# Where the queries and keys of three attention stages are turned: TensorE, or DMA transposes on SyncE's queue

## The chip, the cores and the metric

One Trainium2 chip, eight NeuronCores (two dies: cores 0 to 3 and 4 to 7). Every core runs the same program on one element of the batch of eight, 2048 tokens of width 1024, with no exchange between cores. The metric is the time on the device in microseconds (us) of the slowest core. Each core has five engines with a queue of instructions each: TensorE (PE, matmuls), VectorE (DVE), ScalarE (ACT), GpSimd (POOL) and SyncE (SP, which here only issues DMAs). They meet through semaphores.

## The reference, cut to what matters

One layer of a hybrid encoder: a state-space branch and an attention branch, both gated, mixed, projected and added to the input.

```python
h = rms_norm(x, norm_w)
u_a, z_a, q, k, v, z_b, g = split(h @ w_in)
q = q.reshape(bsz, L, 3, 8, 64)            # 3 patterns, 8 heads
k = k.reshape(bsz, L, 8, 64); v = v.reshape(bsz, L, 8, 64)
q = rope_partial(rms_norm(q, q_norm_w), pos)   # first 16 of 64 channels are rotated
k = rope_partial(rms_norm(k, k_norm_w), pos)
for p, (window, dilation) in enumerate(((128, 1), (512, 4), (2048, 16))):
    o, lse = dilated_band_attention(q[:, :, p], k, v, window, dilation)
...
attn = softmax over the three patterns' lse, times their outputs
y_b = (attn * silu(z_b)) @ w_proj_attn
y_s = bidir_s5(u_a, ...)                   # two linear scans over 2048 tokens
y_a = (glu(gelu(y_s)) * silu(z_a)) @ w_proj_ssm
x = x + (sigmoid(g_a) * y_a + sigmoid(g_b) * y_b) @ w_out
```

A query sees 128 neighbours on each side of its pattern's stride, so scores are banded blocks. Scores need queries and keys with the 64 channels on the partitions, while projection, norm and rotation have tokens there: between the two, every block of 128 tokens is turned.

## The kernel before, in words

Each engine has a program of its own, written out by hand, and every dependency is a semaphore count. Nothing is reordered by a planner: an engine does its instructions in the order in which they are written, and one that waits holds all that is behind it.

The program has four parts. From 0 to 105 us tokens are normalised, turned and projected; to 195 us the inputs of the state-space branch are made. From 195.5 to about 500 us four **attention stages** follow, one for each pair of heads (`hp` 0 to 3), while POOL runs the scan of the state-space branch from 195 to 503.7 us. The last part, to 816 us, is matmuls with weights, where TensorE is nearly full.

An attention stage has 20 steps `t`. `GLIST` (L71) gives each step a group of scores: four of kind C (dilation 16, step 0 to 3), then for each of four blocks of 512 queries the kinds A, B (dilation 1) and E, F (dilation 4). TensorE makes the scores of a step in PSUM (`scores`, L883), ScalarE takes their exponential (L1273), VectorE multiplies that by the band mask, and TensorE multiplies it with the values (`products`, L895). After each F, ScalarE makes the denominators (L1243) and VectorE copies numerators.

Stages 0 to 2 also prepare the next pair of heads, `hp+1`, in 16 blocks of 128 tokens, spread over the steps:

- TensorE projects block i at step i (`proj`, L730: three query patterns and the key, each for two heads, 512 columns in PSUM), the values at steps 0 to 3 (`values`, L745).
- ScalarE squares block i (L1103); VectorE sums the squares, rotates (`rotate`, L1357) and at step i + 1 multiplies by the reciprocal norm (`normalise`, L1374) into `qbf`, a ring of four blocks of 128 tokens by 8 × 64 channels in bf16; it then counts the semaphore `qn`.
- TensorE turns block i at step i + 2 (`turn`, L760): four matmuls with the identity into PSUM bank 3, one for each of the three query patterns and one for the key.
- ScalarE copies them at step i + 3 into `QKT[hp % 2]` (`qk_evac`, L1121): three query blocks at L1126, the key block at L1128 with the scale `kw`, the norm weights of query and key multiplied together, one number for each channel. `QKT` is double-buffered over head pairs: 128 partitions (two heads of 64 channels) × 4 × 2048 tokens.
- SyncE stores the projected values to DRAM (`vtok`) as they come, and when all are stored loads them again in the token order of the two dilations (`v_orders`, L410: eight loads at L428, eight at L432); then it loads the next pair's projection weights `WA` (`load_WA`, L434), once TensorE is done with the ones before.

The first pair's 16 blocks are turned by TensorE in the first part of the program.

The lines of TensorE's loop that set its order in a stage:

```python
for t in range(NG + 1):
    if t < NG:
        scores(hp, t)
    if hp < 3:
        if t < 16:
            proj(hp + 1, t)
        if t < 4:
            for i in range(4 * t, 4 * t + 4):
                values(hp + 1, i)
        if 2 <= t < 18:
            turn(16 * (hp + 1) + t - 2)
    ...
    if t >= 1 and GLIST[t - 1][0] in "BEF":
        products(hp, t - 1)
```

POOL's queue also issues, during the attention stages, DMAs from DRAM to DRAM that convert weights to bf16 (L524: `w_glu`, `w_out` and others) and the weights `wa_d` that `load_WA` reads.

Of the kernel before, what the change touches and what calls it, by code (L numbers as in the profile page):

```python
# [113 lines left out]
NCA = 4  # L114
# [45 lines left out]
def build():  # L160
# [211 lines left out]
    def sync_program():  # L372
# [37 lines left out]
        def v_orders(hp):  # L410

            va, tok = VN[hp % 2], vtok_d[hp]
            if hp == 1:
                Y.wait_ge(S("ga"), 16 - NCA)
                Y.wait_ge(S("ca"), NCA)
                for q in range(9, 16):
                    Y.wait_ge(*szb_stored(q))
            for q in range(4):
                Y.wait_ge(S("v_ev"), 4 * hp + q + 1)
                for h in range(2):  # L420
                    Y.dma_start(out=tok.rearrange("(j p) (h d) -> p h j d", p=128, h=2)[:, h, 4 * q:4 * q + 4, :],
                                in_=va[:, 0, h, 4 * q:4 * q + 4, :]).then_inc(S("d_vout"), 16)
            Y.wait_ge(S("d_vout"), 128 * (hp + 1))
            by4 = tok.rearrange("(j k r) (h d) -> r k h j d", j=4, r=4, h=2)
            by16 = tok.rearrange("(k r) (h d) -> k h r d", r=16, h=2)
            for h in range(2):
                for r in range(4):
                    Y.dma_start(out=va[:, 2, h, 4 * r:4 * r + 4, :],  # L428
                                in_=by16[:, h, 4 * r:4 * r + 4, :]).then_inc(S("d_vin"), 16)
            for h in range(2):  # L430
                for r in range(4):
                    Y.dma_start(out=va[:, 1, h, 4 * r:4 * r + 4, :], in_=by4[r, :, h]).then_inc(S("d_vin"), 16)  # L432

# [6 lines left out]
        v_orders(0)  # L440
# [7 lines left out]
        for hp in range(1, 4):  # L448
            v_orders(hp)
# [17 lines left out]
        Y.wait_ge(S("tr"), 64)  # L467
# [27 lines left out]
        for i in range(4):  # L495
# [3 lines left out]
            Y.dma_start(out=M.wg[n][:], in_=wg_d[i]).then_inc(S("d_wg%d" % n), 16)  # L499
# [15 lines left out]
    def gpsimd_program():  # L515
# [28 lines left out]
        G.memset(M.zst[:], 0.0).then_inc(S("zst"), 1)  # L544
# [111 lines left out]
        G.wait_ge(S("zst"), 1)  # L656
# [61 lines left out]
    def tensor_program():  # L718
# [57 lines left out]
        T.wait_ge(S("d_ll"), 64)  # L776
# [5 lines left out]
        ins.then_inc(S("ll_tr"), 1)  # L782
        x_tile(0)
        for i in range(1, LAG + 18):
            if i < 16:
                x_tile(i)
            if i == 3:
                T.wait_ge(S("d_bias"), 48)
                T.transpose(ps[1][:, 0:24], M.brow[:], identf[0:24, 0:24])
                T.transpose(ps[1][0:16, 32:64], M.drow[:], identf[0:32, 0:32]).then_inc(S("bias_tr"), 1)  # L790
            if i in (4, 5):
# [5 lines left out]
                ins.then_inc(S("b_tr"), 1)  # L797
            if LAG <= i < LAG + 16:
                if i == LAG:
# [4 lines left out]
                    T.transpose(ps[3][:, 0:2], M.wrow[:], identf[0:2, 0:2]).then_inc(S("w_tr"), 1)  # L804
# [118 lines left out]
        def k_group(u):  # L923
            if u >= 2:
                T.wait_ge(S("kall"), u - 1)
            elif u == 0:
# [3 lines left out]
                T.wait_ge(S("qkt"), 64)  # L930
# [11 lines left out]
        def gate(n):  # L942

            if n == 0:
# [3 lines left out]
                T.wait_ge(S("qkt"), 64)  # L948
# [7 lines left out]
        for hp in range(4):  # L956
# [9 lines left out]
                    if 2 <= t < 18:  # L966
# [716 lines left out]
```

## Time and profile before

| what | before |
|---|---|
| median of three runs | 819.24 us |
| the three runs | 819.24, 826.0, 819.0 us |
| profiled execution, span of the slowest of 8 cores | 816.2 us (the cores: 803.8 to 816.2 us) |
| PE busy | 703.9 us (86%) |
| DVE busy | 522.3 us (64%) |
| ACT busy | 412.7 us (51%) |
| POOL busy | 430.6 us (53%) |
| stage 0 / 1 / 2 / 3 of attention begins at | 195.5 / 276.2 / 353.0 / 428 us |

The span is the time from the first to the last instruction of the core shown (core 0). The profile gives no other time of its execution; what starts and ends a run outside its span is in the times of the runs only. Busy shares are over the whole span: the parts of the program have different limits, so a share says little about one stage.

### The profile page before, as it was taken

The numbers are of one execution on the slowest core, as the hardware profiler recorded it, in microseconds if no ns is written. First come the engines' busy times: TensorE is split into PE (matmuls) and PEld (weight loads), VectorE is DVE, ScalarE is ACT, GpSimd is POOL, SyncE is SP. The second block draws the span as 40 slices with busy tenths as digits, with TensorE's granted clock in tenths as the row PEclk, the third lists the DMA queues.
The fourth block names the chain that finished last, engine by engine and source line by source line (L and its number), as shares of the span: only waits on it lengthen the run. The fifth ranks groups of instructions, "written<-read, shape, count | busy, mean of one in ns | idle before, by whom it ended". The sixth has DMA issues, their size and how long they took to land.

```text
span 816.2 us, 18457 instructions; the slowest of 8 cores (803.8 to 816.2 us)
## 1 busy us (share of the span) xinstructions
PE 703.9 (86%) x5785; PEld 401.0 (49%) x5785; DVE 522.3 (64%) x921; ACT 412.7 (51%) x842; POOL 430.6 (53%) x813
## 2 busy tenths in 40 slices
PE   1546799899898899799878987999998998998986
PEld 1424556544555556565554555656443443444432
DVE  2479869896799679858976978644733433342442
ACT  4488665775678467847864455626421220220220
POOL 0089999988999999999997775000000000000000
PEclk9999999999999699999999999978999999999999
DMA  6957636861754577647914292236902402304204
GB/s 166 230 176 133 98 33 95 210 107 38 101 71 85 80 110 101 122 64 103 122 53 157 78 181 66 65 106 190 364 2 74 132 1 82 126 0 129 78 1 154
DMA packets 108663, 87.45 MB, mean 107 GB/s; under 512 B 78336, under 2 KB 93016, under 8 KB 106712
## 3 DMA queue, kind: packets, MB, share of 16 engines
q1 hardware_dynamic: 80088, 65.27, 29.4%
q0 software_dynamic: 25504, 16.52, 16.8%
q10 hardware_dynamic: 2976, 4.49, 1.7%
q8 instruction: 48, 0.79, 0.4%
q14 instruction: 47, 0.39, 0.2%
HBM read 83.66 MB, written 33.54 MB: 144 GB/s over the span
## 4 chain that ended last, share of the span: by engine, by line
PE 71%; DVE 9%; ACT 7%; issue 6%; DMA 4%; SPq 2%; ACTq 1%; DVEq 0%
PE ps L317 70%; ACT PT L1273 2%; DVE xnb L1348 2%; DMA WAf<-w_in 1%; DMA ldt<-ssm_log_dt 1%; SPq L376 1%; DVE ps L1342 1%; ACT rden L1251 1%; ACT rden L1250 1%; DVE qbf L1342 1%; SPq L392 1%; DVE nst L1355 1%; DMA out<-xres 1%; DMA zal<-za_d 1%; DVE PT L1342 1%
## 5 line engine op out<-in xcount | busy, mean ns | idle before, releaser
L317 PE MATMUL ps<-WA,xnT 128*128 128x128 bf16 (+1 forms) x1024 | 157.7, 308 | 21.2 <-DVE qbf L1342 15.2
L317 PEld LDWEIGHTS ps<-WA,xnT 128*128 128x128 bf16 x1024 | 78.1, 100 | 91.9 <-issue 43.7
L317 PE MATMUL ps<-xnT,wg 128*128 128x512 bf16 x512 | 115.7, 379 | 0.1
L1335 ACT ACTIVATE sga<-ps,bias 128x512 f32<-128x512 f32 x32 | 22.0, 687 | 135.8 <-PE ps L317 135.7
L1273 ACT ACTIVATE PT<-ps 128x1024 bf16<-128x1024 f32 (+2 forms) x64 | 61.2, 957 | 38.2 <-PE ps L317 38.2
L317 PEld LDWEIGHTS ps<-xnT,wg 128*128 128x128 bf16 x512 | 50.1, 98 | 60.7 <-issue 0.6
L527 POOL TENSOR_TENSOR PRD<-M,NEWR 128x128 f32<-128x128 f32 x127 | 66.6, 524 | 5.9 <-POOL NEWR L527 0.4
L317 PE MATMUL ps<-QKT 64*128 64x128 bf16 (+3 forms) x624 | 49.7, 286 | 20.0 <-ACT PT L1273 16.3
L1342 DVE TENSOR_TENSOR PT<-PT,s_band 128x1024 bf16<-128x1024 bf16 (+2 forms) x64 | 52.4, 819 | 22.5 <-ACT PT L1273 21.6
L317 PE MATMUL ps<-wo,mixT 128*128 128x512 bf16 x256 | 55.9, 379 | 10.8 <-DVE mixT L1342 10.8
L527 POOL TENSOR_TENSOR SUM<-PRD,SX 128x64 f32<-128x64 f32 x128 | 58.7, 459 | 5.8
L1342 DVE TENSOR_TENSOR m<-ps,sga 128x512 f32<-128x512 f32 x32 | 22.1, 691 | 56.4 <-ACT sga L1335 56.4
L317 PE MATMUL ps<-PT,VA 128*128 128x64 bf16 (+3 forms) x496 | 52.3, 271 | 6.7 <-DVE PT L1342 6.7
L1342 DVE TENSOR_TENSOR xres<-xres,ps 128x512 f32<-128x512 f32 x32 | 21.3, 686 | 53.8 <-DMA xres<-x 32.3
L1103 ACT ACTIVATE sq<-ps 128x512 f32<-128x512 f32 x64 | 38.2, 597 | 24.9 <-PE ps L317 24.5
L1342 DVE TENSOR_TENSOR qbf<-ps,nst 128x512 bf16<-128x512 f32 x64 | 43.7, 684 | 9.0 <-ACT nst L1115 7.0
L527 POOL TENSOR_TENSOR NEWR<-SUM,PRD 128x64 f32<-128x64 f32 x128 | 45.8, 358 | 6.3 <-POOL SUM L527 1.6
L1355 DVE TENSOR_REDUCE nst<-sq 128x8 f32<-128x512 f32 x64 | 43.4, 678 | 8.4 <-ACT sq L1103 7.8
L527 POOL TENSOR_TENSOR SX<-SUE,PRE 128x64 bf16<-128x64 f32 x88 | 48.1, 547 | 0.2 <-POOL NEWR L527 0.2
L1342 DVE TENSOR_TENSOR ps<-rp 128x128 f32<-128x128 f32 x64 | 42.3, 661 | 6.7
L317 PEld LDWEIGHTS ps<-wo,mixT 128*128 128x128 bf16 x256 | 24.7, 98 | 42.0 <-issue 12.7
L317 PEld LDWEIGHTS ps<-PT,VA 128*128 128x128 bf16 x496 | 38.5, 119 | 10.0 <-issue 8.0
(195 smaller groups left out, 1516.6 us busy)
## 6 DMA issues: line engine op xcount, KB each, us to landing
xin<-x SPq DMA_DIRECT2D x16, 512.0 KB, 9.3
xres<-x SPq DMA_DIRECT2D x16, 512.0 KB, 4.2
out<-xres SPq DMA_DIRECT2D x16, 512.0 KB, 4.8
VA<-vtok SPq DMA_DIRECT2D x64, 64.0 KB, 4.1
wg_d<-w_in POOLq DMA_DIRECT2D x4, 1024.0 KB, 10.8
za_d<-zas ACTq DMA_DIRECT2D x16, 256.0 KB, 2.5
zal<-za_d SPq DMA_DIRECT2D x16, 256.0 KB, 4.5
wg<-wg_d SPq DMA_DIRECT2D x4, 1024.0 KB, 16.4
```

The lines of the kernel that those rows point to most:

```text
L317: return T.matmul(out, lhsT, rhs, start=start, stop=stop, skip_group_check=True)
L376: Y.dma_start(out=M.xin[i % 4][:], in_=dr["x"][128 * i:128 * (i + 1), :]).then_inc(S("d_x%d" % (i % 4)), 16)
L392: Y.dma_start(out=M.wqk[:, k, :], in_=dr[nm].unsqueeze(0).broadcast_to([128, 64])).then_inc(S("d_wqk"), 16)
L527: return G.tensor_tensor(out=out, in0=in0, in1=in1, op=op)
L1103: A.activation(out=M.sq[n % 2][:], in_=ps[proj_bank(n)][:].rearrange("p (b d) -> p b d", b=8), func=AF.Square).then_inc(S("sq"), 1)
L1250: A.activation(out=M.rden[0:64, :], in_=ps[6][64:128, :], func=AF.Ln).then_inc(S("rden"), 1)
L1251: A.activation(out=M.rden[64:128, :], in_=ps[7][0:64, :], func=AF.Ln).then_inc(S("rden"), 1)
L1273: A.activation(out=score_cols(kind, i, probs(hp, t)), in_=score_cols(kind, i, psum[:, 4:6, :]), func=AF.Exp, scale=0.125).then_inc(S("exp" ...
L1335: A.activation(out=M.sga[n % 2][:], in_=pt[:], func=AF.Sigmoid, bias=M.bgate[:, k:k + 1]).then_inc(S(kind), 1)
L1342: return V.tensor_tensor(out=out, in0=in0, in1=in1, op=op)
L1348: V.scalar_tensor_tensor(out=M.xnb[i % 3][:], in0=M.xin[i % 4][:], scalar=M.stat[:, i, 3:4], in1=M.normw[:], op0=ALU.mult, op1=ALU.mult).t ...
L1355: V.tensor_reduce(out=M.nst[n % 4][:, 0, :], in_=M.sq[n % 2][:], op=ALU.add, axis=AX.X).then_inc(S("nst_red"), 1)
```

## The change

In stages 0 to 2, the 48 turns of the later head pairs are made by SyncE: `dma_start_transpose` reads one block of `qbf` (128 tokens × 512 channels, bf16, 128 KB) and writes it turned into the block's place in `QKT`. TensorE's turns and ScalarE's `qk_evac` remain for the first pair only. The turn i stands on SyncE's queue in order of i; the value stores and loads of the same stage are now spread between the turns (two stores ahead of each of turns 0 to 3, four loads behind each of turns 6 to 9), and `load_WA` follows the last turn. `normalise` waits for the transpose that last read its ring place (semaphores `d_tr0` to `d_tr3`). Since a transpose can't scale, VectorE multiplies the keys by `kw` in place (`scale_keys`, 128 × 1024 in bf16, after the mask at step 12 and again at step 19), and TensorE's first scores of a stage wait for both.

To make room for new semaphores, some were merged: the small transposes of the first part count in one (`par_tr`), a load of the first part joins `d_ll`, the gate weights use two counts (`d_wg0`, `d_wg1`), and POOL's zero state is counted as one of its steps. Waits on the old turn's counts (`qkt`, `tr`) behind the stages are gone or replaced by waits on `d_tr`.

```diff
-        def v_orders(hp):
+        def v_store(hp, q):
 ...
+        def turn(n):
+
+            hp, i = divmod(n, 16)
+            Y.wait_ge(S("qn"), n + 1)
+            Y.dma_start_transpose(out=M.QKT[hp % 2][:, :, 128 * i:128 * (i + 1)],
+                                  in_=M.qbf[n % 4][:].rearrange("p b d -> p (b d)")).then_inc(S("d_tr%d" % (n % 4)), 16)
 ...
+            for i in range(16):
+                if i < 4:
+                    v_store(hp, i)
+                turn(16 * hp + i)
+                if 6 <= i < 10:
+                    v_load(hp, i - 6)
             if hp < 3:
                 load_WA(hp + 1)
 ...
+            if hp and g == 0:
+                T.wait_ge(S("kscale"), 2 * hp)
 ...
-                    if 2 <= t < 18:
-                        turn(16 * (hp + 1) + t - 2)
 ...
-                if hp < 3 and 3 <= t < 19:
-                    qk_evac(16 * (hp + 1) + t - 3)
 ...
-            if n >= 4:
+            if 4 <= n < 20:
                 V.wait_ge(S("tr"), n - 3)
+            elif n >= 20:
+                V.wait_ge(S("d_tr%d" % (n % 4)), 16 * (n // 4 - 4))
 ...
+        def scale_keys(hp, half):
+
+            for k in range(4):
+                V.wait_ge(S("d_tr%d" % k), 64 * (hp - 1) + 32 * (half + 1))
+            keys = M.QKT[hp % 2][:, 3, 1024 * half:1024 * half + 1024]
+            V.tensor_scalar(out=keys, in0=keys, scalar1=M.kw[:], scalar2=None, op0=ALU.mult).then_inc(S("kscale"), 1)
 ...
+                if hp < 3 and t in (12, 19):
+                    scale_keys(hp + 1, t // 19)
 ...
-            Y.dma_start(out=M.wg[n][:], in_=wg_d[i]).then_inc(S("d_wg%d" % n), 16)
+            Y.dma_start(out=M.wg[n][:], in_=wg_d[i]).then_inc(S("d_wg%d" % (n % 2)), 16)
-        G.memset(M.zst[:], 0.0).then_inc(S("zst"), 1)
+        step(G.memset(M.zst[:], 0.0))
```

The change moves instructions on three engines. First SyncE's queue in the last of the three stages, before, from the last value stores on (`VA_69` is the value buffer, `vtok` its copy in DRAM, `wza` the weights after the stage):

```order
L421 DMA vtok<-VA_69 128x4x64 [waits v_ev]
L421 DMA vtok<-VA_69 128x4x64
L428 DMA VA_69<-vtok 128x4x64 [waits d_vout]
L428 DMA VA_69<-vtok 128x4x64 x7
L432 DMA VA_69<-vtok 128x4x64 x8
L466 DMA wza<-wza_d 128x4096 [waits pq,v_mm]
```

And the same queue now, from turn 6 on (`QKT_67` is the buffer of the next pair's turned blocks, `qbf_73` to `qbf_76` the ring of token blocks):

```order
L437 DMA_TRANSPOSE QKT_67<-qbf_75 128x4x128 [waits qn]
L428 DMA VA_69<-vtok 128x4x64 [waits d_vout]
L428 DMA VA_69<-vtok 128x4x64 x3
L437 DMA_TRANSPOSE QKT_67<-qbf_76 128x4x128 [waits qn]
L428 DMA VA_69<-vtok 128x4x64 x4
L437 DMA_TRANSPOSE QKT_67<-qbf_73 128x4x128 [waits qn]
L431 DMA VA_69<-vtok 128x4x64 x4
L437 DMA_TRANSPOSE QKT_67<-qbf_74 128x4x128 [waits qn]
L431 DMA VA_69<-vtok 128x4x64 x4
L437 DMA_TRANSPOSE QKT_67<-qbf_75 128x4x128 [waits qn]
```

The loads, which stood together behind the stores, now stand in fours between turns, and each turn waits for its block (`qn`). A turn that waits holds the loads behind it, and turn 7 (the third row) is issued behind four loads. In the two stages before, the load of `WA` follows turn 15 in the same way.

VectorE's queue in the last of the three stages, around the mask of step 12, now (`PT` holds the exponentials, `nst` the norms, `rp` a rotation's products):

```order
L1368 TENSOR_REDUCE nst_56<-sq_72 128x8 [waits sq,nst_ln]
L1355 TENSOR_TENSOR rp_48<-ps,s_rope 128x192 [waits sq,rope]
L1355 TENSOR_TENSOR rp_48<-ps,s_rope 128x64
L1355 TENSOR_TENSOR ps<-rp_48 128x8x16 [waits rp]
L1355 TENSOR_TENSOR PT_80<-PT_80,s_band 128x1024 [waits exp]
L1403 TENSOR_SCALAR QKT_67<-QKT_67,kw 128x1024 [waits d_tr0,d_tr1,d_tr2,d_tr3]
L1355 TENSOR_TENSOR qbf_76<-ps,nst_56 128x512 [waits nst_rs,rope,d_tr3]
L1619 COPY num<-ps 64x512 [waits pv,fin]
L1619 COPY num<-ps 64x512
```

The product over the keys (L1403) is new, between the mask and the normalisation of that step; it waits for the transposes of all four ring places. The normalisation behind it waits for a transpose (`d_tr3`) where it waited for TensorE's turn.

TensorE's queue at step 2 of a stage, as a difference:

```order
 L317 MATMUL ps<-WA,xnT 128x128 [waits v_ev]
 L317 MATMUL ps<-WA,xnT 128x128 x31
-L317 MATMUL ps<-s_ident,qbf_73 128x128 [waits qn,qkt]
-L317 MATMUL ps<-s_ident,qbf_73 128x128 x3
 L317 MATMUL ps<-QKT_66 128x128 [waits exp]
 L317 MATMUL ps<-QKT_66 128x128 x7
```

The four matmuls of the turn are gone between the values and the scores of the next step; the same holds at each of the 16 turns of a stage.

## Rows read from the trace of the kernel before

**Rows 1.** Busy by stretch: PE, PEld, DVE, ACT, POOL us (count), PEclk, DMA, GB/s.

```profile
276.20:352.90 76.70, 69.14 (x729) 43.97 (x728) 60.77 (x112) 53.72 (x116) 76.42 (x183) 0.94 0.67 101
298.60:346.00 47.40, 41.04 (x450) 25.69 (x449) 42.14 (x87) 39.50 (x90) 47.29 (x111) 1.00 0.73 117
277.30:298.60 21.30, 21.30 (x201) 13.07 (x200) 15.09 (x23) 11.23 (x23) 21.24 (x53) 0.91 0.60 79
```

**Rows 2.** VectorE's waits, 298.6 to 346 us: total us, times, longest.

```profile
DVE PT L1342 <- ACT PT L1273: 2.1, 2, 1.3
```

**Rows 3.** TensorE's waits over the three stages, 195.5 to 428 us.

```profile
PE ps L317 <- ACT PT L1273: 11.3, 9, 2.0
PE ps L317 <- DVE qbf L1342: 9.9, 7, 2.2
```

**Rows 4.** TensorE's timeline, head: start us, us, operation, [idle before].

```profile
292.42 0.39 PE L317 MATMUL ps<-s_ident,qbf 128*128 128x128 bf16 x4
292.74 1.15 PE L317 MATMUL ps<-QKT 64*128 64x128 bf16 x8
```

**Rows 5.** TensorE's timeline, tail of the first stage.

```profile
262.71 0.38 PE L317 MATMUL ps<-s_ident,qbf 128*128 128x128 bf16 x4 [1.86 <-DVE qbf L1342]
262.93 1.05 PE L317 MATMUL ps<-PT,VA 128*128 128x64 bf16 x12
...
265.50 0.58 PE L317 MATMUL ps<-s_ident,qbf 128*128 128x128 bf16 x4 [1.23 <-DVE qbf L1342]
```

**Rows 6.** Operations on tile QKT: ns min/median/max, first and last start us.

```profile
L1126 ACT ACTIVATE QKT<-ps x64: 472/485/493, 69.6 to 420.6; 128x384 bf16<-128x384 f32 x64
```

**Rows 7.** ScalarE's timeline, tail of the first stage.

```profile
264.07 0.36 ACT L1128 ACTIVATE QKT<-ps,kw 128x128 bf16<-128x128 f32 x1
264.46 0.59 ACT L1250 ACTIVATE rden<-ps 64x512 f32<-64x512 f32 x1
```

**Rows 8.** VectorE's timeline at two masks, then their group on the page.

```profile
261.04 0.80 DVE L1342 TENSOR_TENSOR PT<-PT,s_band 128x1024 bf16<-128x1024 bf16 x1
...
272.74 1.94 DVE L1342 TENSOR_TENSOR PT<-PT,s_band 128x768 bf16<-128x768 bf16 x1 [3.01 <-ACT PT L1273]
...
L1342 DVE TENSOR_TENSOR PT<-PT,s_band 128x1024 bf16<-128x1024 bf16 (+2 forms) x64 | 52.4, 819 | 22.5 <-ACT PT L1273 21.6
```

**Rows 9.** SyncE's timeline, value loads of the third stage, and their landing.

```profile
377.53 4.21 SPq L428 DMA_DIRECT2D VA<-vtok  x8
381.79 23.68 SPq L432 DMA_DIRECT2D VA<-vtok  x8
...
DMA to landing us min/median/max: 2.2/4.7/20.8
```

**Rows 10.** POOL's conversions by tile; the page's landing of w_out.

```profile
L524 POOL DMA_DIRECT2D wo_d<-w_out x1: 835/835/835, 381.7 to 381.7; - x1
...
wo_d<-w_out POOLq DMA_DIRECT2D x1, 2048.0 KB, 23.2
...
L524 POOL DMA_DIRECT2D wglu_d<-w_glu x1: 712/712/712, 266.6 to 266.6; - x1
```

**Rows 11.** VectorE's timeline, third stage: block 6 normalised, mask of step 12.

```profile
385.06 0.69 DVE L1342 TENSOR_TENSOR qbf<-ps,nst 128x512 bf16<-128x512 f32 x1
...
402.24 0.79 DVE L1342 TENSOR_TENSOR PT<-PT,s_band 128x1024 bf16<-128x1024 bf16 x1 [0.27 <-ACT PT L1273]
```

**Rows 12.** WA's landing; VectorE's last block, second stage; TensorE's next projection.

```profile
DMA to landing us min/median/max: 5.5/6.7/7.2
...
342.69 0.69 DVE L1342 TENSOR_TENSOR qbf<-ps,nst 128x512 bf16<-128x512 f32 x1
...
354.05 3.69 PE L317 MATMUL ps<-WA,xnT 128*128 128x512 bf16 x40
```

**Rows 13.** Timelines: POOL's last scan step, VectorE's copy of its states.

```profile
503.41 0.32 POOL L527 TENSOR_TENSOR NEWR<-SUM,PRD 128x64 f32<-128x64 f32 x1
...
511.40 0.42 DVE L1537 CAST SX<-NEWR 128x256 bf16<-128x256 f32 x1
```

More of the change, by code:

```diff
@@ L408, in sync_program, with v_load @@
             Y.dma_start(out=t[:], in_=dr[nm]).then_inc(S("d_band"), 16)
-        def v_orders(hp):
+        def v_store(hp, q):
             va, tok = VN[hp % 2], vtok_d[hp]
[L413 to L423, printed above, removed]
+            Y.wait_ge(S("v_ev"), 4 * hp + q + 1)
+            for h in range(2):
+                Y.dma_start(out=tok.rearrange("(j p) (h d) -> p h j d", p=128, h=2)[:, h, 4 * q:4 * q + 4, :],
+                            in_=va[:, 0, h, 4 * q:4 * q + 4, :]).then_inc(S("d_vout"), 16)
+        def v_load(hp, part):
+            va, tok = VN[hp % 2], vtok_d[hp]
+            if part == 0:
+                Y.wait_ge(S("d_vout"), 128 * (hp + 1))
             by4 = tok.rearrange("(j k r) (h d) -> r k h j d", j=4, r=4, h=2)
             by16 = tok.rearrange("(k r) (h d) -> k h r d", r=16, h=2)
-            for h in range(2):
-                for r in range(4):
+            h = part % 2
+            for r in range(4):
+                if part < 2:
                     Y.dma_start(out=va[:, 2, h, 4 * r:4 * r + 4, :],
                                 in_=by16[:, h, 4 * r:4 * r + 4, :]).then_inc(S("d_vin"), 16)
-            for h in range(2):
-                for r in range(4):
+                else:
                     Y.dma_start(out=va[:, 1, h, 4 * r:4 * r + 4, :], in_=by4[r, :, h]).then_inc(S("d_vin"), 16)
+        def turn(n):
[3 more added lines that the diff above has]
+                                  in_=M.qbf[n % 4][:].rearrange("p b d -> p (b d)")).then_inc(S("d_tr%d" % (n % 4)), 16)
         def load_WA(hp):
@@ L438, in load_WA @@
             Y.dma_start(out=M.WA[:], in_=wa_d[hp - 1]).then_inc(S("d_waq"), 16)
-        v_orders(0)
+        for q in range(4):
+            v_store(0, q)
+        for part in range(4):
+            v_load(0, part)
         load_WA(1)
@@ L448, in sync_program @@
         for hp in range(1, 4):
-            v_orders(hp)
+            if hp == 1:
+                Y.wait_ge(S("ga"), 16 - NCA)
+                Y.wait_ge(S("ca"), NCA)
+                for q in range(9, 16):
+                    Y.wait_ge(*szb_stored(q))
+            for i in range(16):
[4 more added lines that the diff above has]
+                    v_load(hp, i - 6)
             if hp < 3:
@@ L774, in state_input @@
             ins.then_inc(S("u_mm"), 1)
-        T.wait_ge(S("d_ll"), 64)
+        T.wait_ge(S("d_ll"), 80)
         T.wait_ge(S("dt_exp"), 1)
@@ L789, in tensor_program @@
                 T.transpose(ps[1][:, 0:24], M.brow[:], identf[0:24, 0:24])
-                T.transpose(ps[1][0:16, 32:64], M.drow[:], identf[0:32, 0:32]).then_inc(S("bias_tr"), 1)
+                T.transpose(ps[1][0:16, 32:64], M.drow[:], identf[0:32, 0:32]).then_inc(S("par_tr"), 1)
             if i in (4, 5):
@@ L803, in tensor_program @@
                     T.wait_ge(S("d_wqk"), 112)
-                    T.transpose(ps[3][:, 0:2], M.wrow[:], identf[0:2, 0:2]).then_inc(S("w_tr"), 1)
+                    T.transpose(ps[3][:, 0:2], M.wrow[:], identf[0:2, 0:2]).then_inc(S("par_tr"), 1)
                 T.wait_ge(S("x_evA"), i - LAG + 1)
@@ L1576, in vector_program @@
                 if hp == 3 and t == 0:
-                    V.wait_ge(S("tr"), 64)
+                    for k in range(4):
+                        V.wait_ge(S("d_tr%d" % k), 192)
                     tt(M.Dm[:], identf[0:16, 0:16].unsqueeze(1).broadcast_to([16, 32, 16]),
```

22 lines of the change are left out of this document (9 added, 13 removed).

## Prediction

> **What bounds the kernel now.** I read the per-stretch busy times first, because the change touches three of the attention stages alone, then the waits of VectorE and TensorE inside them, then single rows. An attention stage takes 76.7 us and is not one stretch but three [rows 1]. In its head (steps 0 to 4, projections and values) TensorE never idles: 21.30 busy of 21.30. In its middle (steps 5 to 16) VectorE is the engine without room: its only wait of size over 47.4 us is 2.1 us for exponentials [rows 2], the rest of what looks idle being gaps between its own dependent instructions. TensorE has 41.04 us of work there and ScalarE 39.50 [rows 1]. In the tail (steps 17 to 20) nobody is full; scores, exponential and mask follow each other. So ScalarE, from which the change takes most, bounds no stretch. Over all three stages TensorE waits 11.3 us for exponentials and 9.9 us for normalised tokens [rows 3]: that is what relief could return at best, and most of the second lies behind VectorE.
>
> **What is removed.** 48 turns: four matmuls on TensorE and two copies on ScalarE each. On TensorE a turn takes 0.32 us from its first matmul to the next instruction in the head [rows 4] and 0.22 in the tail [rows 5]: 48 × 0.22 = 10.6 us of work. On ScalarE it is 0.485 and 0.36 us [rows 6, 7], with the overlap of the two 0.85 at most, 41 us of work. What of it lies on the path, per stage:
> - Head: the turns of steps 2 and 3 stand on the full engine, 2 × 0.32 = 0.64 us gained. The turn of step 4 falls where VectorE takes over, and I count none.
> - Middle: VectorE sets the pace, so TensorE's turns return nothing. The copies stand ahead of ScalarE's exponentials, and of VectorE's 2.1 us of waits for these [rows 2] I take a quarter as theirs: 0.5 gained (bounds 0 and 2.1).
> - Tail: the turn holds TensorE until 262.71, then products start at 262.93 [rows 5], while their mask was ready at 261.04 + 0.80 = 261.84 [rows 8]: up to 0.9 us earlier. ScalarE's denominators start at 264.46, as the key copy ends at 264.07 + 0.36 [rows 7]. They would then wait for those products; I take 0.5 gained (bounds 0 and 0.9). Late next is the exponential after them.
>
> **What is added on VectorE.** Two multiplications a stage over 128×1024 keys. No row shows this operation on this shape; the nearest is the mask product over 128×1024 with two bf16 inputs, 0.819 us on average [rows 8]. One input less cannot cost more than that row's worst neighbour, 1.94 us [rows 8], nor less than nothing; I take 0.5. The first (step 12) stands in the full middle and costs its 0.5. The second (step 19) follows the last mask, 272.74 + 1.94, and runs beside the 1.3 us of products that TensorE does before it needs scaled keys: hidden, unless the keys have not landed. Sum per stage so far: −0.64 − 0.5 − 0.5 + 0.5 = −1.1 us; three stages, −3.4 us.
>
> **What is added on SyncE's queue.** 48 transposes of 128 KB stand between the value stores and loads, each waiting for one token block. Behind a waiting transpose stand value loads, and at the end of a stage the next weights (WA). Nothing in the trace shows the price of a transpose. The nearest row is the value load, 64 KB, issued in 4.21 / 8 = 0.53 us and landing after a median of 4.7 us [rows 9]; I take twice the bytes, so about 1.1 us of queue, and about 5 us to land. A ring place is written again four steps later: the middle's 12 steps take 47.4 us [rows 1], so four take 15.8, and less the normalisation and the mask a block has some 14 us. The key products want it no sooner, so this is hidden in the first two stages. Two places are not covered:
> - Third stage, step 8. SyncE's loads are not evenly fast. Once POOL issues the conversion of w_out at 381.7 (23.2 us to landing) [rows 10], eight value loads take 23.68 us to issue, and one lands only after 20.8 us [rows 9]. Before, that harms nobody, as these loads are wanted a stage later. Now the block normalised at 385.06 [rows 11] is followed by four such loads and then by transpose 7, which the key product of step 12, after the mask at 402.24 + 0.79 = 403.0 [rows 11], waits for. If the four loads move no faster than those did, transpose 7 lands when the conversion ends, 381.7 + 23.2 = 404.9, plus some 2 us (the shortest landing is 2.2 [rows 9]): 407, a wait of 4.0 us on the full engine (bounds 0, as on a core whose loads meet the conversion later, and 8).
> - The next WA load moves behind the last transpose. In the second stage the last block is ready at 342.69 + 0.69 = 343.4; 1.1 us for the transpose and 6.7 to 7.2 to land [rows 12] give 351.2 to 351.7 against a need at 354.05 less the gain of 1.1. Hidden by about one microsecond, with a conversion beside it; I count 0.5 us (bounds 0 and 3).
>
> The other edits (shared counters of the early transposes and gate weights, the zero state counted as a step) cost nothing: each shared count ends with a load or matmul that the same engine wants in the next instruction anyway.
>
> **Sum.** −3.4 + 4.0 + 0.5 = +1.1 us against the profiled execution, whose span is 816.2 us. The median of the three runs is 819.24, 3.0 us more, and the two others are 819.0 and 826.0; I put the profiled execution at that median. Forecast: 819.2 + 1.1 = 820.3, said as 820.
>
> A rule of the Trainium skill speaks against the change: "VectorE: DVE Perf Modes", section "The three transpose paths", puts a 128×128 bf16 transpose at 390 ns on TensorE and 1309 ns on the DMA crossbar. Four of these in a row would be an estimated 5.2 us a turn; sixteen with 24 other issues then need 16 × 5.2 + 12.7 = 96 us in a stage of 76.7, and the kernel would take 819 + 3 × 19 = 877 us. No run here shows it yet, and the TensorE row agrees only in that a turn there is cheaper (0.22 us for four, pipelined).
>
> **Rivals.**
> - A, the queue becomes the bound: transposes go one at a time, each holding SyncE's queue until it has landed. With the value load's 4.7 us [rows 9] a stage needs 16 × 4.7 + 24 × 0.53 = 87.9 us, 11.2 more than 76.7: 819 + 34 = 853 us. It decides from (76.7 − 12.7) / 16 = 4.0 us a transpose. For it: a transpose has twice a load's bytes. Against: loads overlap today, eight in 4.21 us. The rule on the crossbar above would make this one worse.
> - B, transposes pass the conversions as slowly as the slowest value load, 20.8 us [rows 9], without holding the queue. In the third stage four blocks then come every 20.8 instead of some 14 us while the conversion lasts, 23.2 × 6.8 / 15.8 = 10 us lost instead of 4. At the end of the first stage the last block is ready at 265.50 [rows 5], just before the conversion of w_glu is issued at 266.6 [rows 10]; landing at 286 it holds back the key product of 274.7 by 11 us. 819.2 − 3.4 + 10 + 11 + 0.5 = 837 us. It decides where a landing exceeds 9.2 us at a stage's end. For it: the loads of the third stage. Against: those were issued many at once. "DMA: Bandwidth & Descriptors", section "Queues, rings and completion order" of the Trainium skill says that a DMA engine takes turns between queues packet by packet, by which a transfer in narrow packets loses to one in wide packets, as in this rival; rows 9 agree with it for value loads.
> - C, faster: the waits of rows 3 go, with the 10.6 us of turns, up to 32 us in all. POOL's scan does not move with this, and caps it: its last state ends at 503.41 + 0.32, and VectorE takes it up at 511.40 [rows 13], 7.7 us later. TensorE has older states to go on with meanwhile, for which I take another 1.3: 819.2 − 9 = 810 us. For it: ScalarE loses 41 us. Against: VectorE's full middle, which gets work added.
>
> **Chances.** Forecast 0.59, A 0.12, B 0.18, C 0.11. A measurement of this kernel tells about 1% from no change, 811.0 to 827.4. The forecast's bounds, with the gain at nothing and 11.0 us of delays, or at 9 us and no delay, are 810 to 830, nearly all within that 1%. Faster 0.10, within 1% 0.60, slower 0.30. To leave out no more than 2 in 10 the range takes in B and not A: 811 to 839.
>
> **What would show it.** Right, if VectorE's middle keeps its length and TensorE's waits there grow; if ScalarE has some 41 us less with no shorter middle; if the one long wait of the third stage is VectorE's at the key product, ending in a DMA. Wrong, if transposes land after more than 9 us outside a conversion, if SyncE's queue is still issuing transposes when step 19 comes, if TensorE waits for WA, or if VectorE's stretched operations get shorter as ScalarE and TensorE leave.

## The result, and the profile after

The changed kernel takes **836.8 us** (median of five runs, 831.8 to 848.9) where the kernel before takes 819.2 (817.3 to 826.0): the ratio is 1.019, with a 95% interval of 1.014 to 1.025. It is slower, by about 2%. Two of the five runs fell in a slower state of the chip, which the ratio leaves out and the median does not. The profiled execution spans 830.7 us on its slowest core; it is the fastest of the five, and what the others lose beyond it stands in no trace.

The page of the changed kernel: span, busy times, and the chain that ended last by engine (share of the span).

```profile
span 830.7 us, 17961 instructions; the slowest of 8 cores (808.4 to 830.7 us)
PE 697.5 (84%) x5593; PEld 388.3 (47%) x5593; DVE 525.1 (63%) x927; ACT 382.3 (46%) x746; POOL 429.3 (52%) x813
PE 61%; DMA 12%; DVE 8%; issue 7%; ACT 6%; SPq 4%; ACTq 0%; DVEq 0%
```

ScalarE is 30 us lighter and TensorE 6 us, as the change intends. But DMA now holds 12% of the chain that sets the end, where it held 4%, and the cores have drifted apart: 808 to 831 us, where they lay between 804 and 816.

The time is that of the slowest of eight cores, so I read the stages core by core: the time from the first exponential of a stage (ScalarE, on `PW`) to that of the next. Medians and maxima over the eight cores, in us; the runs below are explained with the experiments.

| kernel | stage 0, median / max | stage 1 | stage 2 |
|---|---|---|---|
| before | 80.8 / 83.6 | 76.3 / 76.8 | 75.1 / 76.5 |
| changed | 77.8 / 79.6 | 73.5 / 86.9 | 81.7 / 83.9 |
| e1_wo | 77.4 / 78.7 | 75.6 / 82.0 | 74.5 / 77.1 |
| e2_conv | 77.2 / 79.1 | 72.4 / 76.0 | 72.3 / 73.3 |
| e3_bconv (of before) | 78.4 / 81.7 | 75.3 / 77.0 | 74.8 / 75.0 |
| e4_ring6 | 77.6 / 79.3 | 74.9 / 85.3 | 76.8 / 81.3 |
| e5_all | 81.6 / 87.0 | 81.9 / 90.7 | 74.5 / 76.0 |
| e11_scan | 74.6 / 76.3 | 86.7 / 92.9 | 76.6 / 79.1 |
| e14_wo_ring6 | 78.1 / 79.3 | 73.7 / 88.6 | 73.9 / 75.1 |
| e10_bscan (of before) | 76.4 / 78.0 | 74.8 / 75.7 | 74.8 / 76.5 |
| e12_rows | 77.8 / 79.3 | 74.4 / 79.8 | 76.4 / 80.3 |
| e13_cols | 78.6 / 79.3 | 74.9 / 85.8 | 77.3 / 79.3 |

(Stage 0 is the prediction's "first stage", stage 2 its "third".) Where nothing was in the way, stages got shorter by some 3 us. Stage 2 got longer on every core, and stage 1 by 10 us on two cores, 0 and 3. Core 3, the slowest, against itself before (815.8 us): it begins stage 0 1.3 us later, gains 1.9 there, loses 9.7 in stage 1 and 8.8 in stage 2, is level in stage 3 up to the last exponential and gains 3.0 after it: 1.3 − 1.9 + 9.7 + 8.8 − 3.0 = 14.9 = 830.7 − 815.8.

**Where stage 2 loses.** Core 3's timelines of POOL, SyncE and VectorE (start, us, operation, idle time before): the conversion that answers to [rows 10], the queue of [rows 9], and the normalisation of the same block, number 6, as in [rows 11].

```profile
383.20 0.83 POOL L542 DMA_DIRECT2D wo_d<-w_out  x1
...
383.87 1.19 SPq L437 DMA_TRANSPOSE QKT<-qbf  x1
386.35 1.41 SPq L415 DMA_DIRECT2D vtok<-VA  x2
387.86 20.20 SPq L437 DMA_TRANSPOSE QKT<-qbf  x4
408.15 2.16 SPq L428 DMA_DIRECT2D VA<-vtok  x4
...
404.09 0.69 DVE L1355 TENSOR_TENSOR qbf<-ps,nst 128x512 bf16<-128x512 f32 x1 [7.97 <-DMA QKT<-qbf]
```

The transposes of this stage by tile: ns to issue and us to landing, each min/median/max.

```profile
L437 SPq DMA_TRANSPOSE QKT<-qbf x16: 1174/1186/14221, 374.2 to 436.9; - x16
...
DMA to landing us min/median/max: 2.4/3.1/20.1
```

And what was in flight there (the DMA view of 384 to 410 us: by queue, packets, MB and share of the 16 engines; by issue, count, KB and median us to landing):

```profile
q0 software_dynamic: 1040, 2.10, 64.0%
q1 hardware_dynamic: 4676, 0.90, 29.2%
...
wo_d<-w_out POOLq DMA_DIRECT2D x1, 2048.0 KB, 23.1
...
vtok<-VA SPq DMA_DIRECT2D x2, 64.0 KB, 20.1
QKT<-qbf SPq DMA_TRANSPOSE x5, 5.8
```

A transpose takes 1.18 us to issue and lands after 2.4 us at the least and 3.1 at the median of this stage. The conversion of w_out is issued at 383.20 and lands 23.1 us later, at 406.3. The transpose of block 2, issued right behind it at 383.87, lands 20.1 us later, at 404.0; the next one, which took 14.2 us to issue, and the value stores between them land at 406.5 to 407.4. On five of the eight cores the first transpose that SyncE issues into the unbroken conversion lands within 3 us of the conversion's end. On cores 2, 4 and 6 one that is issued within 1.5 us of the conversion's own issue lands after 10.8 to 14.1 us, 7 to 11 us before that end, and the next within 3 us of it. On core 3 VectorE stands 7.97 us, until 404.09, at the normalisation of block 6, which needs the ring place of block 2, and with VectorE everything stands.

**Where stage 1 loses, on cores 0 and 3.** Core 3's timelines again: TensorE's first projections of this stage and of the next, VectorE's normalisation and key product, SyncE's load of WA.

```profile
280.40 6.27 PE L317 MATMUL ps<-WA,xnT 128*128 128x512 bf16 x40 [3.49 <-DMA WA<-wa_d]
...
342.79 0.69 DVE L1355 TENSOR_TENSOR qbf<-ps,nst 128x512 bf16<-128x512 f32 x1 [2.39 <-DMA QKT<-qbf]
...
353.57 0.42 SPq L444 DMA_DIRECT2D WA<-wa_d  x1
361.58 0.76 DVE L1403 TENSOR_SCALAR QKT<-QKT,kw 128x1024 bf16<-128x1024 bf16 x1 [2.49 <-DMA QKT<-qbf]
...
364.81 5.08 PE L317 MATMUL ps<-WA,xnT 128*128 128x512 bf16 x40 [1.16 <-DMA WA<-wa_d]
```

The longest landing of a transpose in this stage is 12.4 us, about as long as one gate weight's conversion takes (12.9 us, median of the page's four). Three transposes of core 3 land late with a conversion: issued at 295.82, 330.73 and 348.29 they land at 307.0, 342.7 and 360.6, beside the conversion of w_proj_attn (294.87 to 306.5) and those of two gate weights (329.65 to 342.4, 347.75 to 361.0). Here no single wait is large: 3.5 for WA at the start, 2.4 and 2.5 at two places, and steps in between that follow late. On core 1 transposes also land after up to 10.4 us in this stage, but no engine waits for one, and it loses nothing. There WA was issued at 334.43, 19 us earlier than on core 3, and 12 us earlier counted from the begin of the stage.

### The profile page after: what moved, and what is told of

The parts are those of the page before. It is cut to its first block, busy times and chain, and to the rows that moved or that the text cites. A ratio compares the mean times of both kernels' runs of the same rounds, so it can differ in the third digit from the quotient of the medians.

```text
span 830.7 us, 17961 instructions; the slowest of 8 cores (808.4 to 830.7 us)
## 1 busy us (share of the span) xinstructions
PE 697.5 (84%) x5593; PEld 388.3 (47%) x5593; DVE 525.1 (63%) x927; ACT 382.3 (46%) x746; POOL 429.3 (52%) x813
## 4 chain that ended last, share of the span: by engine, by line
PE 61%; DMA 12%; DVE 8%; issue 7%; ACT 6%; SPq 4%; ACTq 0%; DVEq 0%
PE ps L317 61%; DMA QKT<-qbf 4%; DMA WA<-wa_d 3%; DMA wg<-wg_d 2%; DMA xin<-x 1%; DVE qbf L1355 1%; DVE nst L1368 1%; DMA ldt<-ssm_log_dt 1%; SPq L428 1%; SPq L437 1%; ACT PT L1286 1%; DVE xnb L1361 1%; ACT junk L1095 1%; ACT nst L1123 1%; SPq L392 1%
## 5 line engine op out<-in xcount | busy, mean ns | idle before, releaser
L317 PE MATMUL ps<-WA,xnT 128*128 128x128 bf16 (+1 forms) x1024 | 162.4, 313 | 29.4 <-DVE qbf L1355 19.9
L317 PEld LDWEIGHTS ps<-WA,xnT 128*128 128x128 bf16 x1024 | 79.3, 101 | 102.6 <-issue 56.6
L317 PE MATMUL ps<-wo,mixT 128*128 128x512 bf16 x256 | 57.6, 387 | 10.9 <-DVE mixT L1355 10.9
L545 POOL TENSOR_TENSOR PRD<-M,NEWR 128x128 f32<-128x128 f32 x127 | 63.4, 499 | 5.6
L545 POOL TENSOR_TENSOR NEWR<-SUM,PRD 128x64 f32<-128x64 f32 x128 | 49.6, 387 | 20.0 <-DVE SX L1355 13.8
L1355 DVE TENSOR_TENSOR PT<-PT,s_band 128x1024 bf16<-128x1024 bf16 (+2 forms) x64 | 49.8, 780 | 15.8 <-ACT PT L1286 15.3
L1355 DVE TENSOR_TENSOR qbf<-ps,nst 128x512 bf16<-128x512 f32 x64 | 43.7, 683 | 19.3 <-DMA QKT<-qbf 10.4
L1355 DVE TENSOR_TENSOR ps<-rp 128x128 f32<-128x128 f32 x64 | 45.8, 716 | 6.7
L317 PEld LDWEIGHTS ps<-QKT 64*128 64x128 bf16 x624 | 25.5, 117 | 47.3 <-issue 42.1
## 6 DMA issues: line engine op xcount, KB each, us to landing
wg_d<-w_in POOLq DMA_DIRECT2D x4, 1024.0 KB, 12.9
```

Source lines behind the costliest of these rows:

```text
L317: return T.matmul(out, lhsT, rhs, start=start, stop=stop, skip_group_check=True)
L545: return G.tensor_tensor(out=out, in0=in0, in1=in1, op=op)
L1355: return V.tensor_tensor(out=out, in0=in0, in1=in1, op=op)
```

## Experiments

My theory T from these traces: transposes themselves are quick; those that meet one of POOL's conversions land late, and the ring of four token blocks turns that into a stop of VectorE. Rivals: the queue or the transposes are slow whatever POOL does (Q), or moving a conversion only moves the harm (L).

**e1_wo: w_out's conversion behind the last transpose.**

```diff
-            if k == 71:
-                rows(wo_d, "w_out", "c_late")
+            if k == 92:
+                rows(wo_d, "w_out", "c_wa1")
```
(with the waits for it moved to the load that uses it)

> The changed kernel, but POOL issues the conversion of w_out after scan step 92 (some 435 us, behind the last transpose) and not after step 71 (380 us). Theory T (transposes that meet a conversion land late, and the ring of four token blocks then stops VectorE's normalisation): VectorE's waits for a transpose in the third stage, 8.0 us on core 3, are gone on all cores, that stage takes 73 to 75 us and not 77 to 84, and the whole is 837 - 8 = 829 us. Rival Q (SyncE's queue or the transposes themselves are slow, whatever POOL does): waits and time stay, 837 us. Rival L (the conversion does the same harm where it now stands, to the last stage's loads): the third stage is shorter and the fourth or the last part as much longer, 837 us.

Measured: 827.5 us, ratio 1.006 (1.003 to 1.009). Stage 2 takes 74.5 us at the median, where it took 81.7; VectorE waits for no transpose in it on any core. This is T's number, and Q falls. L is not excluded for a part: the stages gained, but the kernel is still 6 us above the 821.6 of the kernel before, run beside it ("What stays open" says where that lies).

**e2_conv and e3_bconv: the four gate weights' conversions moved as well, in the changed kernel and in the one before.**

```diff
-            if k in (43, 50, 57, 64):
+            if k in (96, 100, 104, 108):
```
(and w_out after step 92)

> The changed kernel, but the four conversions of gate weights (308 to 366 us) and that of w_out are all issued after scan steps 92 to 108, behind the last transpose. Theory T: beside the 8 us of the third stage, the 10 us that cores 0 and 3 lose in the second stage are gone, no transpose lands after more than 8 us, the three stages take some 73 us each, about 3 less than before the change; the whole is 819 - 6 = 813 us, or up to 819 if POOL's scan caps it. Rival Q: 837 us. Rival L: the last part waits for gate weights or stage four for its loads, 825 us or more.

> The kernel before the change, with the same five conversions moved as in the run before. Theory T: nobody in the kernel before waits for what these conversions delay (the value loads are wanted a stage later), so the time stays, 819 us within 3. Rival: the conversions disturb every kernel alike, then this one is 3 to 8 us faster than 819 and what the moved conversions give back to the changed kernel is not owed to its transposes.

Measured: 844.1 us (1.026, interval 1.023 to 1.029) and 843.7 us (1.024, 1.022 to 1.027). Rival L is right on the whole time, and my expectation for the kernel before missed by 25 us. The reason is in POOL's waits from 405 to 530 us on core 3 of each (total us, times, longest). Of e2_conv:

```profile
POOL wg_d L536 <- issue: 25.9, 1, 25.9
```

Of e3_bconv:

```profile
POOL wg_d L518 <- issue: 35.2, 1, 35.2
```

I had put five conversions some 8 us apart. POOL stands at an issue for 26 to 35 us, its scan with it, and stage 3 waits for the scan's states. Cores 0 and 3 did get back their 10 us of stage 1, which takes 76.0 us at most, though transposes still land there after up to 12.7 us, as two other conversions stay in that stage. Stage 2, however, these two kernels show undisturbed. In e2_conv's stage 2 the transposes of core 3 look so (tile view, 365 to 440 us):

```profile
L437 SPq DMA_TRANSPOSE QKT<-qbf x13: 1174/1176/1702, 367.0 to 408.1; - x13
...
DMA to landing us min/median/max: 2.4/2.5/3.4
```

Beside 20.1 us in the changed kernel the longest landing is 3.4 (4.2 on the eight cores). Without conversions nothing is late, and stage 2 takes 72.2 us in the mean of eight cores against 74.9 in e3_bconv: the change gains **2.6 us** in a stage where nothing collides. ScalarE's first exponentials of stages 2 and 3 on core 3 (its timeline), in e3_bconv 430.70 − 355.93 = 74.8 us apart:

```profile
355.93 1.01 ACT L1275 ACTIVATE PW<-ps 128x1024 bf16<-128x1024 f32 x1
...
430.70 1.01 ACT L1275 ACTIVATE PW<-ps 128x1024 bf16<-128x1024 f32 x1
```

In e2_conv 418.51 − 346.37 = 72.1:

```profile
346.37 1.01 ACT L1288 ACTIVATE PW<-ps 128x1024 bf16<-128x1024 f32 x1
...
418.51 1.01 ACT L1288 ACTIVATE PW<-ps 128x1024 bf16<-128x1024 f32 x1
```

**e4_ring6: six ring places instead of four.** Two more blocks lie in a part of HB[2] that is written later.

```diff
+    M.qbf += [sb("qbf%d" % (4 + i), HB_ + 8192 + a, ...) for i, a in enumerate((3072, 2048))]
-   in_=M.qbf[n % 4] ... S("d_tr%d" % (n % 4))
+   in_=M.qbf[i % 6] ... S(RING6[i % 6][0])
```

> The changed kernel with six places in the ring of token blocks and not four; conversions stay where they are. Theory T: transposes land as late as before (up to 20 us in the third stage), but a block has two more steps, some 7 us, before its place is wanted: VectorE's waits for a transpose fall from 8.0 us at the worst place to 1 to 3, the whole to 837 - 6 = 831 us. Rival Q (the queue can't keep up): the wait comes a step or two later and is as long, 837 us.

Measured: 830.7 us (1.0085, 1.005 to 1.012), as T expected of the time. Transposes are as late as before (up to 21.2 us on core 4), yet no normalisation waits for one on any core. The 1 to 3 us that I expected to be left are more, and at another place, the key product: core 4's VectorE in stage 1 (275 to 365 us):

```profile
DVE QKT L1416 <- DMA QKT<-qbf: 8.1, 1, 8.1
```

So the ring is the link between a late transpose and the stop. More places help until the keys are needed: the key product waits on six cores, for 0.2 to 8.1 us.

**e5_all: both edits, and WA loaded from ScalarE's queue at step 17.**

```diff
-            if hp < 3:
-                load_WA(hp + 1)
+                if hp < 2 and t == 17:                # ScalarE's program
+                    A.dma_start(out=M.WA[:], in_=wa_d[hp + 1]).then_inc(S("d_waq"), 16)
```

> The changed kernel with three edits: w_out's conversion behind the last transpose, six ring places, and the load of WA issued by ScalarE at step 17, past SyncE's waiting transposes. Theory T with the scan as a cap (POOL's scan ends some 309 us after stage 0 begins, whatever the stages do, and the last part follows it): VectorE's normalisation waits for no transpose, TensorE at most 1 us for WA, stages 1 and 2 take 72 to 74 us on all cores, and yet the whole is 819 to 823 us, level with the kernel before. Rival (the stages set the end): three stages of 2.7 us less give 819 - 8 = 811 us.

Measured: 833.3 us (1.014, 1.009 to 1.019). Missed. TensorE waits for WA nowhere, but VectorE waits for keys on every core. The longest wait is core 5's, at the end of stage 1 (waits, 268 to 368 us), then what the load of WA did to the last transpose of stage 0, on core 3 (tile views of `QKT` and `WA`):

```profile
DVE QKT L1420 <- DMA QKT<-qbf: 17.6, 3, 14.2
...
L446 SPq DMA_TRANSPOSE QKT<-qbf x1: 1182/1182/1182, 259.7 to 259.7; - x1
DMA to landing us min/median/max: 8.6/8.6/8.6
...
L1308 ACTq DMA_DIRECT2D WA<-wa_d x1: 358/358/358, 259.7 to 259.7; - x1
DMA to landing us min/median/max: 8.2/8.2/8.2
```

The load (1.28 MB) now runs beside the last transposes. On core 3 the two are issued together and land at 268.0 and 268.3; in e14_wo_ring6, with the load behind, the last transpose of stage 0 lands after 2.4 us on every core. Core 5's 14.2 us are another matter: its last transposes land with a gate weight's conversion, at 361.1, when WA had long landed (348.6). The place of the load behind the transposes was right; I had made another long transfer for them to meet.

**e14_wo_ring6: the same without the move of WA.** The edits are those of e1_wo and e4_ring6.

> The changed kernel with the two edits that each helped: w_out's conversion behind the last transpose (e1_wo, 827.5 us) and six ring places (e4_ring6, 830.7); WA stays on SyncE's queue. Theory T: VectorE's normalisation waits for no transpose, what is left are waits of scale_keys and for WA where the gate weights' conversions run late in the second stage (0 to 6 us on some cores), and the scan holds the rest: 821 to 825 us, level with the kernel before within 0.5%. Rival (the two edits remove the same waits, so the second adds nothing to the first): 827 us.

Measured: 827.2 us (1.0067, 1.003 to 1.010). The rival's number: the ring adds nothing to e1_wo in the time. Against e5_all, which differs in WA alone, it is 6 us faster. Seven cores lose nothing in stages 1 and 2 (71.6 to 75.8 us each), but core 4's stage 1 takes 88.6, and it is the slowest core. VectorE's waits on core 4, 275 to 370 us, and on a core without losses, core 1, 410 to 520 us:

```profile
DVE QKT L1418 <- DMA QKT<-qbf: 10.3, 1, 10.3
...
DVE SX L1574 <- POOL NEWR L555: 11.5, 6, 2.9
```

Core 4's keys met the gate weights' conversions. Core 1 has its gain, and hands it back behind stage 2, where VectorE waits for POOL's scan.

**e10_bscan and e11_scan: is the scan a cap?** POOL makes the even states for one group of 32 only, in the kernel before and in e1_wo.

```diff
-                gt(pre[:], M.M8[:], both, ALU.mult)
+                gt(pre[:, 0:1], M.M8[:, 0:1], both[:, 0:1], ALU.mult)
```
(and the two additions behind it alike)

> The kernel before the change with a lighter scan: POOL makes the even states for one group of 32 only (part of the result is left out), so that its scan can't be late. Theory (scan as a cap): cores that end their stages early no longer wait for POOL; the time falls to what the stages allow, 812 to 816 us. Rival (no cap): 819 us, unchanged.

> The changed kernel with w_out's conversion behind the last transpose, as in e1_wo (827.5 us), and the same lighter scan as in e10_bscan. Theory (the stages gain 2.7 us each where no transpose is late, and the scan hides it): without the scan's hold this one is 806 to 813 us, at or below e10_bscan. Rival (the loss of e1_wo against the kernel before has nothing to do with the scan): it stays 6 us above e10_bscan.

Measured: e10_bscan 817.2 us, ratio 0.995 (0.992 to 0.997) to the kernel before. That is some 4 us, but it does not show the scan as a cap. In the kernel before VectorE waits for a state of POOL's only on cores 5 and 7, for 3.5 and 4.5 us in all. And of the 5.1 us by which the spans of the eight cores shrink in the mean, 2.9 lie in stage 0 and 0.9 in stage 1, ahead of any such wait: the same 113 VectorE instructions of stage 0 take 62.4 us in sum where they took 68.9. A lighter POOL also shortened VectorE's work, and this experiment does not part the two. e11_scan takes 832.3 us (1.014, 1.008 to 1.019), 15 us above e10_bscan, and both expectations missed. A faster scan issues its conversions closer together: on core 3 of e11_scan from 283.45 to 313.95 three gate weights go out, where the changed kernel needs from 310.61 to 347.75. Stage 1 takes 86.7 us at the median, with VectorE waiting for transposes on every core (core 3, 265 to 356 us):

```profile
DVE qbf L1357 <- DMA QKT<-qbf: 15.3, 3, 10.6
```

Nothing of the attention was touched in it. That is T again, by a road I had not planned: the same conversions, denser, and the stage loses 11 us more than in e1_wo. What the changed kernel would do without a wait for the scan stays unmeasured.

**e12_rows and e13_cols: is it the width of the packets?** w_out's conversion in four DMAs, by rows (packets as wide as before) or by columns (a quarter of the width).

```diff
+            if k in (71, 74, 77, 80):
+                G.dma_start(out=wo_d[:, 2 * i:2 * i + 2, :], in_=dr["w_out"][256 * i:256 * i + 256, :]...)   # e12_rows
+                G.dma_start(out=wo_d[:, :, 256 * i:256 * i + 256], in_=dr["w_out"][:, 256 * i:...]...)       # e13_cols
```

> The changed kernel, w_out's conversion cut by rows into four DMAs after scan steps 71, 74, 77 and 80: the same bytes, packets as wide as before (2 KB). Theory P (on each DMA engine a transpose's 256-byte packets alternate with the conversion's packets, so the width of the latter sets how late a transpose lands): each piece delays as much as before while it lasts, a transpose lands after up to 10 us or more, the third stage takes 77 to 82 us and the whole 832 to 837 us. Rival S (the length of one unbroken conversion is what harms): gaps between pieces let transposes through, third stage 73 to 76, whole 828 us.

> As e12_rows, same steps and bytes, but cut by columns, so that its packets are 512 bytes wide. Theory P: a transpose lands after at most 8 us here, VectorE waits 0 to 2 us for one in the third stage, which takes 73 to 76 us; the whole is 828 us, as with w_out out of the way (e1_wo, 827.5). Rival B (bytes in flight matter, not their packets): as e12_rows.

Measured: 829.4 us (1.012, 1.006 to 1.018) and 833.1 us (1.015, 1.011 to 1.020). Core 0, 375 to 408 us, from the DMA view and the tile view: POOL's queue, the pieces' landing and that of the transposes. Of e12_rows:

```profile
q0 software_dynamic: 1051, 1.55, 32.5%
...
wo_d<-w_out POOLq DMA_DIRECT2D x3, 512.0 KB, 7.8
...
DMA to landing us min/median/max: 2.4/5.4/8.5
```

Of e13_cols:

```profile
q0 software_dynamic: 3120, 1.57, 41.2%
...
wo_d<-w_out POOLq DMA_DIRECT2D x4, 512.0 KB, 8.5
...
DMA to landing us min/median/max: 2.4/6.3/8.3
```

Three times the packets for the same bytes, and the transposes land alike (over the eight cores the longest landing in stage 2 is 8.5 to 10.6 us in e12_rows and 7.1 to 11.0 in e13_cols): theory P falls. Rival S holds: the longest landing follows the length of one unbroken DMA, 8.5 us beside pieces of 7.8 to 8.5, 20.1 beside 23.1 on core 3 of the changed kernel. This experiment's rival B, if it means the bytes in flight at once, is not told from S, as a shorter piece also has fewer of them. A ring of four blocks nearly has room for the short landing and not for the long one. Why e13_cols is 4 us slower than e12_rows stays open: in its profile stage 1 of cores 1 and 7 takes 85.8 and 84.4 us, where gate weights are converted in both kernels alike, but the slowest is core 2, which loses nothing there (75.3).

**e7_act and e9_wait: what the gain consists of.** On e2_conv, ScalarE's two copies are put back with nobody reading them (46 of 48 steps), or TensorE waits for each block where its turn stood.

```diff
+                    A.activation(out=M.spare[:, t % 2, 0:384], in_=ps[3][:, 0:384], func=AF.Copy)      # e7_act
+                    A.activation(out=M.spare[:, t % 2, 384:512], in_=ps[3][:, 384:512], func=AF.Copy, scale=M.kw[:])
+                    T.wait_ge(S("qn"), 16 * (hp + 1) + t - 1)                                         # e9_wait
```

> e2_conv (conversions out of the second and third stage, whose median is 72.3 us there against 75.0 in the kernel before with the same move) with ScalarE's two key and query copies put back at 46 of the 48 steps, reading bank 3 and writing to a spare place nobody reads. Only the stages' lengths count. Theory V (ScalarE bounds no stretch): 72.3 to 72.8 us. Rival A (the copies were ahead of the exponentials on the path): back to 74 to 75 us.

> e2_conv with TensorE waiting for each normalised block where its turn stood, but without the turn's matmuls. Only the lengths of the second and third stage count. Theory W (the turn's wait for VectorE's block held the scores and products behind it; that is the larger part of the gain): 73.5 to 74.5 us. Rival M (the matmuls' own time on TensorE is the gain, 16 x 0.22 to 0.32 us): 72.3 us, unchanged.

Each ran once (853.4 and 847.7 us in all, late for the same reason as e2_conv). I compare stage 2, where these runs show no wait for a DMA but one of 0.8 us for WA, on one core. Means over eight cores: e3_bconv 74.9, e2_conv 72.2, e7_act 73.0, e9_wait 71.6 us. The copies cost some 0.8 of the 2.6 us, not much more than the 0.6 by which e9_wait lies below e2_conv, and the wait for the block nothing. W falls. The remaining 1.8 us, with the price of VectorE's key product in it, should be the matmuls' own time on TensorE; that was not tried by itself, nor was the turn's second wait, for its bank to be copied (`qkt`). (In stage 1 e7_act lies at 76.0 at the median, above e3_bconv's 75.3, but there an engine waits for a transpose or for WA on seven of its cores.)

## Why the prediction was right or wrong

The measured 836.8 us lies within 811 to 839, near its upper end. The forecast itself, 820 and no change, is wrong. The time is that of rival B, 837, but that is partly luck: of its two delays the one in the third stage came and the one at the end of the first did not, while a delay in stage 1 on two cores, which it did not have, is about as large, and the stages gained more than it counted. Its 10 us is also too large by its own figures: four blocks every 20.8 us lose 23.2 × 6.8 / 20.8 = 7.6 us.

- **The gain per stage, −1.1 us.** The sign is right, the size is off: 2.6 where nothing collides. ScalarE's copies were worth some 0.8, near the 0.5 counted for the middle. The larger part is probably TensorE's, the remainder above. ScalarE's busy time fell by 30 us and not by 41, TensorE's by 6 and not by 10.6. In the head the median steps 2, 3 and 4, from one exponential of ScalarE to the next, lasted 5.1, 4.6 and 3.0 us in e3_bconv and 4.8, 4.1 and 2.4 in e2_conv: 1.4 us, where I had 0.64 and counted nothing for step 4. The sentence that ScalarE bounds no stretch was too hard, and so, it seems, was the one that the middle returns nothing on TensorE. [rows 3] gave the bound, 21.2 us over three stages; I took too little of it.
- **The key product, 0.5 us.** Right. The six of core 3 take 598 to 2261 ns with a median of 644, one of them stretched as the mask of [rows 8] was.
- **The price of a transpose, 1.1 us of queue and 5 to land.** Right for the queue (1.18); undisturbed landing is better, 2.4 to 4.2 (e2_conv, stage 2). Rival A falls with it: no stage is held by SyncE's queue in e2_conv. The Trainium skill's "VectorE: DVE Perf Modes", section "The three transpose paths", led to an estimated 5.2 us a turn; the row says 1.18 us of queue and 2.4 to landing, and the measurement decides.
- **Stage 2, +4.0 us.** The cause, w_out's conversion, is right; place and size are not. I had transpose 7 late behind four value loads, and VectorE's wait at the key product of step 12. In fact transposes were late from number 2 on (counted from 0), before any value load, and VectorE's wait, 8.0 us on core 3, is at the normalisation, for its place in the ring. The step that failed is "so this is hidden": I gave a block 14 us of room and let transposes land in 5, although [rows 9] held a landing of 20.8 us and [rows 10] a conversion of 23.2; the measured landing is 20.1. Taken together these rows were rival B, at 0.18.
- **Rival B's end of stage 0.** Did not happen. On every core the last transpose of that stage was issued before the conversion of w_glu, on core 3 at 267.66 against 268.91, and landed after 2.4 to 3.0 us. In its place came the conversions of w_proj_attn and of the gate weights in stage 1, which no rival named. Beside rival B the prediction cites the Trainium skill's "DMA: Bandwidth & Descriptors", section "Queues, rings and completion order", that a DMA engine takes turns between queues packet by packet, and concludes that a transfer in narrow packets loses. The width of the packets did not matter here (e12_rows, e13_cols); the length of one unbroken conversion did.
- **WA, +0.5 us.** Mis-sized: TensorE waits 0.4 to 4.6 us for it by core.
- **One core for eight.** The sum was made on core 0 of one execution. The delays fall differently on each core, and the slowest of eight sets the time: stage 1 is 2.8 us shorter at the median and 10 us longer at the maximum. No term stood for that.
- **The scan as a cap** (rival C). Seen as a limit on cores whose stages are short: VectorE waits 3.5 and 4.5 us for it on two cores of the kernel before, and 11.5 us on an undelayed core of e14_wo_ring6. What it costs the whole is not shown (e10_bscan).

**What stays open.** e1_wo and e14_wo_ring6 remain 5 to 6 us behind the kernel before, on cores whose stages are shorter. The traces show where. In the mean of the eight cores the three stages gain 3.6 and 3.4 us, the fourth loses 1.2 and 1.1, and the time from its last exponential to the end grows from 320.2 us to 325.5 and 326.3. The new place of w_out's conversion alone is not the reason: e5_all has it too, and 319.5 us there. Two things differ. VectorE waits for POOL's scan 4.1 and 5.2 us in the mean, where in the kernel before it waits 1.0 and in e5_all hardly at all. And the mean granted clock of that part (as a share of 2.4 GHz) is 0.963 and 0.969, where it was 0.976. The slowest core of e1_wo's profile, core 1, has no wait for the scan and a clock of 0.945 there, so the scan is not all of it; what lowered the clock, and the share of each, was not tried. e14_wo_ring6's slowest core is the one that met the gate weights. No kernel here beats the one before, except e10_bscan, which leaves out work.

## What to carry to other kernels

A transfer that an engine waits for within a few microseconds is not priced by its own duration but by the longest unbroken transfer that can be in flight beside it: compare that length with the room of the ring, and cut or move the long transfer first. Where the metric is the slowest of many cores, a delay that strikes two of eight counts in full. And before a chain is shortened, look for a parallel one that ends beside it, since it can keep a part of what the first gains.

## What was not expected of the hardware

- Transfers of 64 to 128 KB from SyncE, issued while a 2 MB conversion from POOL ran, landed on five of eight cores about when it ended (20.1 us beside 23.1 on core 3); on three a transpose landed earlier, after 10.8 to 14.1 us. With the conversion in four pieces, a quarter of the packet width changed nothing (8.3 us and 8.5).
- POOL stood 25.9 to 35.2 us at the issue of a conversion when three others had been issued within 17 us (e2_conv, e3_bconv).
- Two kernels that differ only in POOL's scan (e1_wo, e11_scan) differ by 11 us in a stage of attention.
- With less work on POOL the same VectorE instructions got shorter: 113 of stage 0 take 62.4 us in sum in e10_bscan and 68.9 in the kernel before (mean of eight cores).
